# Later places for the second half's transposes, and x loads interleaved with the first weight chunks

**Profiler page.** One profiled execution on the slowest core, in us unless ns is written; L12 is line 12 of the kernel. 1 busy time (PEld: TensorE's weight loads), 2 busy tenths in 40 slices (PEclk: granted clock), 3 DMA queues, 4 the chain that ended last, 5 costly groups with the idle time before them and its releaser, 6 DMA issues.

```text
span 3326.3 us, 40028 instructions; the slowest of 8 cores (3320.6 to 3326.3 us)
## 1 busy us (share of the span) xinstructions
PE 3202.1 (96%) x17008; PEld 1605.6 (48%) x17008; DVE 912.2 (27%) x1667; ACT 723.0 (22%) x1572; POOL 245.1 (7%) x394
## 2 busy tenths in 40 slices
PE   5999999999889999999999999799999999999998
PEld 4777644655335444444444444344444444444443
DVE  2444213223633112012012054632021021121245
ACT  3555213223424000000000042322000000000234
POOL 0000000000020000000000001201000000000000
PEclk9999999999999999999999999899999999999999
DMA  8332522132264534434434534666435435435452
GB/s 211 107 109 96 88 40 43 23 63 41 53 172 80 98 64 89 76 64 89 76 64 89 95 61 106 156 174 114 76 64 89 76 64 89 76 64 89 70 89 102
DMA packets 102786, 289.98 MB, mean 87 GB/s; under 512 B 35536, under 2 KB 39248, under 8 KB 95568
## 3 DMA queue, kind: packets, MB, share of 16 engines
q0 software_dynamic: 54368, 196.27, 34.6%
q1 hardware_dynamic: 41712, 83.61, 7.8%
q10 hardware_dynamic: 6528, 7.54, 0.7%
HBM read 459.31 MB, written 24.31 MB: 145 GB/s over the span
## 4 chain that ended last, share of the span: by engine, by line
PE 91%; DVE 3%; DMA 3%; ACT 3%; issue 1%; POOL 0%; DVEq 0%; SPq 0%; ACTq 0%
PE bank L608 50%; PE bank L627 37%; DMA xb<-xs 2%; DMA recf<-rec_d 1%; PE bank L766 1%; PE bank L733 1%; PE bank L705 1%; PE bank L812 1%; PE bank L640 1%; PE bank L713 1%; ACT xn L995 0%; DVE Tp L1166 0%; PE bank L702 0%; ACT xnb L1008 0%; DVE fsum L1212 0%
## 5 line engine op out<-in xcount | busy, mean ns | idle before, releaser
L608 PE MATMUL bank<-hn,wn 128*128 128x512 bf16 x5632 | 1217.5, 379 | 0.0
L608 PEld LDWEIGHTS bank<-hn,wn 128*128 128x128 bf16 x5632 | 550.9, 98 | 663.6
L627 PE MATMUL bank<-wn,ff 128*128 128x512 bf16 x2816 | 611.0, 379 | 0.0
L1065 ACT ACTIVATE sg<-bank 128x512 f32<-128x512 f32 x240 | 143.2, 597 | 1705.2 <-PE bank L608 1579.8
L627 PE MATMUL bank<-wn,hn 128*128 128x512 bf16 x2048 | 462.6, 383 | 3.3 <-ACT hn L942 1.9
L627 PEld LDWEIGHTS bank<-wn,ff 128*128 128x128 bf16 x2816 | 275.0, 98 | 329.4
L1266 DVE TENSOR_TENSOR ff<-sg,bank 128x512 bf16<-128x512 f32 x176 | 121.1, 688 | 1081.9 <-PE bank L608 1081.9
L608 PE MATMUL bank<-xa,wn 128*128 128x512 bf16 (+1 forms) x2304 | 411.4, 336 | 3.9 <-ACT uT L916 2.2
L627 PEld LDWEIGHTS bank<-wn,hn 128*128 128x128 bf16 x2048 | 201.3, 99 | 246.3 <-issue 11.4
L608 PEld LDWEIGHTS bank<-xa,wn 128*128 128x128 bf16 x2304 | 225.4, 99 | 161.3 <-issue 9.6
L1249 DVE TENSOR_TENSOR h<-bank,h 128x512 f32<-128x512 f32 x256 | 175.7, 690 | 407.9 <-PE bank L627 407.9
(11 more groups left out here) (97 smaller groups left out, 1750.8 us busy)
## 6 DMA issues: line engine op xcount, KB each, us to landing
wn<-wg POOLq DMA_DIRECT2D x88, 512.0 KB, 7.2
wn<-wu POOLq DMA_DIRECT2D x88, 512.0 KB, 7.4
wn<-wd POOLq DMA_DIRECT2D x88, 512.0 KB, 5.6
xb<-xs SPq DMA_DIRECT2D x32, 1024.0 KB, 6.2
wn<-wi POOLq DMA_DIRECT2D x40, 512.0 KB, 16.6
wn<-wo POOLq DMA_DIRECT2D x32, 512.0 KB, 10.5
wn<-wl POOLq DMA_DIRECT2D x32, 512.0 KB, 10.9
out<-yb SPq DMA_DIRECT2D x16, 1024.0 KB, 4.3
```

The costliest lines, as they stand in the source:

```text
L608: inst = nc.tensor.matmul(dst, lhs(k), rhs(k), start=(k == 0), stop=(k == KC - 1))
L627: inst = nc.tensor.matmul(dst, lhs(k), slots_n[SLOT[c]][:, kk, :], start=(n == 0 and kk == 0 and not begun), stop=(n == len(cs) - 1 and kk ...
L1065: nc.scalar.activation(sg[i % 3][:], psum(f), AF.Silu if f[0] == "G" else AF.Sigmoid).then_inc(gated.sem, gated.tick(f))
```

**Timings so far.**

| what | value |
|---|---|
| time, median of 3 runs | 3332.1 us (3331.88 to 3337.51) |
| the profiled execution, its own time | 3328.21 us |
| its span on the slowest core | 3326.3 us |
| PE busy | 3202.1 us, 96% |
| DVE, ACT, POOL busy | 27%, 22%, 7% |
| PE busy from 0 to 20, 20 to 40, 40 to 60, 60 to 80 us | 1.86, 10.32, 15.77, 15.48 us |
| DMA share in the same four stretches | 0.90, 1.03, 1.01, 0.77 |
| PE busy and granted clock from 2070 to 2080 us | 4.24 us, 0.66 |
| DMA share from 2130 to 2140, 2140 to 2150, 2150 to 2160 us | 1.04, 0.98, 1.01 |

**Task.**

```python
xn = rms_norm(h, norm_mix_g[i])
proj = xn @ w_in[i]                                            # (B,S,5120)
...
y_pool = pool_mixer(u_pool, pool_w[i], pool_scale[i])         # (B,S,512)
y_attn = dilated_mixture_attention(q, k, v, rel_bias)         # (B,S,1536)
h = h + jnp.concatenate([y_pool, y_attn], axis=-1) @ w_out[i]
hn = rms_norm(h, norm_ffn_g[i])
h = h + (jax.nn.silu(hn @ w_gate[i]) * (hn @ w_up[i])) @ w_down[i]
gate = jax.nn.sigmoid(rms_norm(h, norm_ple_g[i]) @ w_ple_gate[i])
h = h + gate * (p[i] @ w_ple_proj[i])
```

**Modification.** It has two parts. The `MT` steps of the second half move in the plan: those of the first block of a pair to 6.9 after its `FC` (from 6.5), those of the second to 10.5, so that one `LP` and one `LG` step lie between them; the two parts of a block now stand next to each other, and the copies move along. `RL` moves by 0.4. At the start, x tiles 1, 2 and 3 wait for the V chunks 0, 2 and 3 to have landed; V chunk 2 waits for x tile 0, and the K chunks that are fifth and seventh in the list wait for x tiles 2 and 3. Before, the x tiles waited for no chunk, and the fifth, seventh and ninth chunks waited for x tiles 1, 2 and 3.

```diff
-def mix_block(t, b, tau, fe=None):
+def mix_block(t, b, tau, fe=None, turn=6.5):
...
-    at(f + 6.5, "MT", t, b, 0)
-    at(f + 7.1, "E", ("MT", t, b, 0))
-    at(f + 6.7, "MT", t, b, 1)
-    at(f + 7.3, "E", ("MT", t, b, 1))
+    at(f + turn, "MT", t, b, 0)
+    at(f + turn + 0.6, "E", ("MT", t, b, 0))
+    at(f + turn + 0.2, "MT", t, b, 1)
+    at(f + turn + 0.8, "E", ("MT", t, b, 1))
...
                 for n, bb in enumerate((b - 1, b)):
                     at(T + (0.2 if bb == b else -7.5), "MP", 1, bb)
-                    mix_block(1, bb, T - 3.4 + 0.2 * n, T + 3.9 + 0.1 * n)
+                    mix_block(1, bb, T - 3.0 + 0.2 * n, T + 3.9 + 0.1 * n, 6.9 + 3.6 * n)
...
             def load(n, c):
-                if n in (4, 6, 8):
-                    z = n // 2 - 1
+                if n in (2, 4, 6):
+                    z = (0, 2, 3)[n // 2 - 1]
                     pool.wait_ge(xb_in[z % 3], z)
...
                     z = s[1]
                     if z == 0:
                         continue
+                    if z in (1, 2, 3):
+
+                        c = ("V", 2, (0, 2, 3)[z - 1])
+                        sp.wait_ge(slot_in[SLOT[c]], c)
                     if z >= 3:
                         sp.wait_ge(normed, z - 3)
```

**Estimate beforehand.** TensorE, busy for 96% of the span, was taken to bound the kernel, so only its idle stretches could be won. Sum: 3332.1 - 10.5 (three pairs) - 1.5 (fourth) = 3320.1 us; 8 in 10 between 3310 and 3329.

**Effect.** Run time stayed within half a per cent, down by 0.2%.

The changed kernel takes 3328.72 us (median of 17 runs) against 3336.19 us for the kernel before on the same chips, a ratio of 0.998 with a 95% interval of 0.9971 to 0.9989. It is faster by some 7 us, about half of the 12 us forecast. (Runs in which one die was slowed are left out of the ratios.) The profiled execution took 3328.21 us before and 3328.58 us after. So single spans are not compared here, but where in the span the cores gain and lose.

A forecast was written before the change was run, and what follows sets the result against it.

The forecast's parts named there:

- the overlap behind the pairs: Stage after the four pairs: the sum subtracted 10.5 and 1.5 us for the pairs, with no term for this stage.
- The late sums: Fourth pair, end of first half: gains only 1.5 us, since its sums land late with DMA share about 1.
- Three pairs at 3.5 us each: End of first half: moving the second block's transposes removes TensorE's wait for the second scaling, 10.5 us over three pairs.
- The start at 0, with 4 us either way,: Kernel start, DMA full to 60 us: same bytes reordered, tile behind x tile 3 lands about as before; 0 gain.
- The way to a slower kernel: Queues empty at start handovers, x tile 4 12 us later; late sums eat pairs' gain: about 3341 us; slower 0.06.

**Why the forecast had the direction and half the size.**

The kernel was forecast at 3320 us, 12 us faster; it measured 3328.72 us, with a ratio of 0.998 (0.9971 to 0.9989) to the kernel before, some 7 us faster.

**Main cause.** The pairs' transposes did gain what was claimed, and most of it was given back one stage later, in the output projection of the second half, where full DMA engines set the pace: VectorE adds TensorE's results to h there, and the loads of x into h came no earlier than before. In the mean of the cores of the profiled executions TensorE stood 12.8 us ahead at the last pair (2140.3 for 2153.1 us) and 2.2 us ahead at the following norm (2217.9 for 2220.1 us). Between the two it waited 11.7 us for VectorE's additions, which waited for the DMA; before, 0.3 us. The x of the last block was there at 2187.4 us for 2186.9. With these loads (8 MB a core) left out of both kernels, the changed one was 17 us faster than the one before (ratios 0.9933, from two executions, and 0.9985), and no such wait was left. The matmuls behind the wait were slower, too: the granted clock was 0.53 from 2180 to 2190 us and 0.78 in the next 10 us on core 0, and 2.3 us in the mean were lost to slower matmuls from the last pair to the norm.

**The step that failed** is the overlap behind the pairs: the sum took 10.5 us of the first three pairs as final and put nothing against them for the stage behind. Of the full DMA engines it said only "the fourth gains less, 1.5 us by my estimate: the DMA share is about 1 there, so its sums land late"; they were seen, but priced on one transfer. In their place the runs showed 11.4 us more of waiting for h, 10.6 us of the lead lost. Part of it is the order of transfers. TensorE being earlier also freed weight slots earlier: the last four chunks of the output projection went out at 2163 us on core 0, for 2178 us on the slowest core before, and ran beside the h loads. In the mean block 6's h came 2.5 us later than before, at 2182.1 us. With these four chunks held until the first of block 7's h was in, it came at 2170.4 us, and TensorE's wait for the additions fell from 11.7 to 0.3 us. But the chunks themselves were then 7 to 12 us late, and the lead at the norm was 3.8 us of 13.0 (2216.3 for 2220.1 us). The DMA engines were busy for 98 to 102% of each 10 us from 2150 to 2190 us on core 0: the order decided which transfer was late, and one was late in either order; only with the h loads left out was none. The Trainium skill says in "DMA: Bandwidth & Descriptors", under queues, rings and completion order, that each DMA engine takes turns between the queues that have work. The trace fits this: the chunks go by GpSimd's queue and h by SyncE's, and holding one moved the other by 11.8 us in the mean.

**The late sums**, for which the fourth pair was given 1.5 us in place of 3.5, did cost something. TensorE ran out of work at 2135.4 us on core 0, and had the last pair's first transposes at 2144.94 us; on the slowest core before it was 2150.97 and 2156.44 us. In the mean its idle time there went from 6.1 to 8.6 us, while the waits within the pair, 2.45 and 0.68 us on each core before, are gone: 0.6 us gained for the 1.5 of the forecast. The loads of these sums took 18.3 us before and 20.8 us after, on those two cores. With the h loads left out of both kernels the idle time was 3.1 and 5.9 us, so the h loads cost each kernel some 3 us there, and the change's own 2.5 us is not theirs. Eight weight chunks go out together just before these loads, at 2116 us on core 0, where the kernel before issues four before them and four after (at 2125.75 and 2137.02 us on core 5). That they are the cause is not shown.

**Three pairs at 3.5 us each** was right in mechanism and close in size: from the first pair's transposes to the last pair's the cores took 76.4 us in the mean for 87.5, 11.2 us less although the last pair's sums came later. The wait for GpSimd's second block is gone; that for a bank stayed, 2.76 us for 2.61, since ScalarE comes to its copies only after VectorE's addition to h.

**The start at 0, with 4 us either way,** missed a small gain. With the changed order of x and weights alone the kernel had a ratio of 0.9988 (0.9978 to 0.9998), and the first scores started 2.5 us earlier; in the full change they started 1.0 us earlier. x tile 1 came some 10 us later, as the waits for chunks suggest, but TensorE's later waits shrank. The forecast said that the tile behind the constants, tile 4, lands when it did. In the mean of the cores ScalarE came to it at 60.7 us before, at 57.3 us in the full change and at 53.7 us with the changed start alone; on the slowest core of the full change it was 60.84 us.

**How the 7 us divide** stays open. With the changed places of the transposes alone the ratio was 0.999 (0.9981 to 1.0), with the changed start alone 0.9988; both intervals are wider than the difference of the two. In the profiled execution of the changed places alone nothing was left at the norm (2220.4 for 2220.1 us). The 2.2 us that the profiled executions differ by there is less than the 7 us in the times; 2.4 us of that is that the profiled execution of the kernel before was a quick one (3323.9 us in the mean of its cores, for 3326.3 us over 22 executions).

**The way to a slower kernel** that was named had two parts. Gaps in the queues at the start were to bring x tile 4 12 us later; it came 3.5 us earlier in the mean. Late sums in full queues were to eat the pairs' gain; this pointed at the right stretch and mostly at the wrong transfer.

**What to carry to other kernels.**

A gain of TensorE just ahead of a stretch in which the DMA engines are full may be only lent, as here: list the transfers that the next stage waits for, when each could land, and how far the buffers reach, here six banks. Waits that VectorE already has for a DMA, though TensorE never feels them, say where the lead can end. And an engine that runs earlier frees slots earlier, so prefetches that nobody needs yet get among those that are needed now; an explicit wait for those moves the delay, but here only leaving loads out took it away.

**What the runs showed that was not expected.**

A tiny VectorE instruction beside GpSimd's scaling is held for all of it: the sum of two 128x4 tiles (L1212) takes 0.16 us alone and 2.73 us when the scaling of 2.75 us runs. An addition to h takes 2.75 us for 0.69 there. ScalarE's norm pass starts only behind that addition, and its copies behind the pass, so some of the wait for a bank comes from this. "SBUF — State Buffer" of the Trainium skill says, under the two separate sides, that VectorE and GpSimd share one pair of ports, which one instruction holds to its end; the durations agree.

After the longer gaps at the first three pairs TensorE's next 16 matmuls took 4.1 to 5.2 us before the change and mostly 3.9 to 5.3 us after it, for 3.62 us where no gap stands before them; at the second pair of cores 4 and 7 after the change a gap of some 2.7 us cost nothing (3.62 us). The granted clock had a mean of 0.66 from 2070 to 2080 us before, where TensorE had just waited 2.84 and 2.61 us, and of 0.53 from 2180 to 2190 us after, where it waited 10.61 us.
